# Two output tiles at a time in the middle groups of a squared-ReLU MLP

### Which function is being tuned?

```python
hn = rmsnorm(h, norm_mlp[i])
h = h + jnp.square(jax.nn.relu(hn @ mlp_w_up[i])) @ mlp_w_down[i]
```

### What was edited?

In the loop over groups 1 and 2 TensorE works on the two output tiles of a panel at once: for each k the two tiles take the high-by-high, then the low-by-high, then the high-by-low matmul in alternation, each tile in a bank of its own. Up tiles now use banks 0 to 3 and down tiles banks 4 to 7. Both tiles of a pair are signalled at the pair's last two matmuls. TensorE waits for `n_ok` ahead of the loop, since bank 7 is used in it, and for the additions of the down tiles behind it. The first and the last group stay as they were.

```diff
+        def pair_bank(base, m):
+            return bank[base + m % 4]
+
+        def pair_products(pe, base, m0, s, X, k):
+            tiles_ = [(pair_bank(base, m), panel_tile(s, k, m % 2)) for m in (m0, m0 + 1)]
+            for o, c in tiles_:
+                nc.tensor.matmul(o, wH[:, s, c], X[0][:, k, :], start=(k == 0), stop=False)
+            for o, c in tiles_:
+                nc.tensor.matmul(o, wL[:, s, c], X[0][:, k, :], start=False, stop=False)
+            return [nc.tensor.matmul(o, wH[:, s, c], X[1][:, k, :], start=False, stop=(k == KT - 1)) for o, c in tiles_]
+
+        def up_pairs_pe(pe, i, g, n0, X):
+            for m in range(0, KT, 2):
+                s = (n0 + m // 2) % 2
+                pe.wait_ge(panel_lo, n0 + 8 * g + m // 2 + 1)
+                if m >= 4:
+                    pe.wait_ge(hid_f, 8 * (GROUPS * i + g) + m - 2)
+                for k in range(KT):
+                    last = pair_products(pe, 0, m, s, X, k)
+                for t in last:
+                    t.then_inc(tile_done, 1)
+
+        def down_pairs_pe(pe, i, g, n0, Y):
+            for m in range(0, KT, 2):
+                s = (n0 + 4 + m // 2) % 2
+                pe.wait_ge(panel_lo, n0 + 8 * g + 4 + m // 2 + 1)
+                pe.wait_ge(down_read, 8 * (GROUPS * i + g) + (m - 2 if m >= 4 else 0))
+                for k in range(KT):
+                    if m == 0:
+                        pe.wait_ge(hid_lo, 8 * (GROUPS * i + g) + k + 1)
+                    last = pair_products(pe, 4, m, s, Y, k)
+                for t in last:
+                    t.then_inc(tile_done, 1)
...
-                nc.scalar.activation(hid[:, m % 2, :], bank[m % 2], ACT.Relu).then_inc(hid_f, 1)
+                nc.scalar.activation(hid[:, m % 2, :], pair_bank(0, m) if paired else bank[m % 2], ACT.Relu).then_inc(hid_f, 1)
...
-                nc.vector.tensor_tensor(acc[:, m, :], bank[4 + m % 2], acc[:, m, :], ALU.add).then_inc(down_read, 1)
+                nc.vector.tensor_tensor(acc[:, m, :], pair_bank(4, m) if paired else bank[4 + m % 2], acc[:, m, :], ALU.add).then_inc(down_read, 1)
...
             norm_pe_bc(pe, u - 1)
+            pe.wait_ge(n_ok, norms_bc(u - 1))
             with pe.Fori(1, GROUPS - 1) as g:
-                up_pe(pe, i, g, n0, u, X, Y, False)
-                down_pe(pe, i, g, n0, u, Y)
+                up_pairs_pe(pe, i, g, n0, X)
+                down_pairs_pe(pe, i, g, n0, Y)
+            pe.wait_ge(down_read, 8 * (GROUPS * i + GROUPS - 1))
             up_pe(pe, i, GROUPS - 1, n0, u, X, Y, False)
...
-                up_act(act, i, g, n0, Y, extra)
+                up_act(act, i, g, n0, Y, extra, True)
...
-                down_dve(dve, i, g, n0, u, False, extra)
+                down_dve(dve, i, g, n0, u, False, extra, True)
```

More of the change, by code:

```diff
@@ L1253, in down_pe, with up_act @@
                 last.then_inc(tile_done, 1)
-        def up_act(act, i, g, n0, Y, extra):
+        def up_act(act, i, g, n0, Y, extra, paired=False):
             for m in range(KT):
@@ L1282, in up_dve, with down_dve @@
                 nc.vector.tensor_tensor(Y[1][:, m, :], hid2[:, m % 2, :], Y[0][:, m, :].bitcast(F32), ALU.subtract).then_inc(hid_lo, 1)
-        def down_dve(dve, i, g, n0, u, last, extra):
+        def down_dve(dve, i, g, n0, u, last, extra, paired=False):
             for m in range(KT):
```

### What does the profiler show before the change?

One profiled execution on the slowest core, in us unless ns is written; L12 is line 12 of the kernel. 1 busy time (PEld: TensorE's weight loads), 2 busy tenths in 40 slices (PEclk: granted clock), 3 DMA queues, 4 the chain that ended last, 5 costly groups with the idle time before them and its releaser, 6 DMA issues.

```text
span 1658.7 us, 20213 instructions
## 1 busy us (share of the span) xinstructions
PE 1549.5 (93%) x7474; PEld 1239.4 (75%) x7474; DVE 819.4 (49%) x1183; ACT 609.3 (37%) x1017; POOL 285.2 (17%) x309
## 2 busy tenths in 40 slices
PE   6899999999976999999999898969999999999987
PEld 4777777777764888888888786845688888888876
DVE  4446555645543343443435657758554343434743
ACT  6334343434411342322223442258543232314334
POOL 4552445334500101000000211000011000000112
PEclk9999999999955999999999999968999999999998
DMA  5111111110100133222332222631222333233221
GB/s 134 52 51 46 33 25 51 29 47 25 51 26 0 64 102 102 92 94 93 101 102 76 102 76 59 144 78 26 59 90 93 102 102 101 76 101 102 80 73 51
DMA packets 145797, 120.76 MB, mean 73 GB/s; under 512 B 23585, under 2 KB 141634, under 8 KB 145730
## 3 DMA queue, kind: packets, MB, share of 16 engines
q1 hardware_dynamic: 145730, 119.86, 24.0%
HBM read 112.50 MB, written 2.10 MB: 69 GB/s over the span
## 4 chain that ended last, share of the span: by engine, by line
PE 79%; DVE 10%; issue 3%; ACT 2%; DVEq 2%; SPq 2%; POOL 2%; POOLq 1%; DMA 1%; ACTq 0%
PE psum L143 21%; PE psum L145 20%; PE psum L144 20%; PE psum L781 3%; PE psum L771 2%; PE psum L711 2%; PE psum L787 2%; DVE xScaled L980 2%; SPq L1527 1%; PE psum L712 1%; PE psum L702 1%; ACT wH L127 1%; DVE xScaled L972 1%; DVE wL L135 1%; PE psum L1609 1%
## 5 line engine op out<-in xcount | busy, mean ns | idle before, releaser
L143 PE MATMUL psum<-aH,wH 128*128 128x512 f32 x896 | 366.4, 409 | 6.0 <-DVE wL L135 4.5
L145 PE MATMUL psum<-aL,wH 128*128 128x512 f32 x896 | 350.6, 391 | 0.0
L144 PE MATMUL psum<-aH,wL 128*128 128x512 f32 x896 | 350.4, 391 | 0.0
L135 DVE TENSOR_TENSOR wL<-wRaw,wH 128x2048 fp32r<-128x2048 f32 (+1 forms) x124 | 241.8, 1954 | 146.8 <-ACT wH L127 140.7
L143 PE MATMUL psum<-bH,wH 128*128 128x512 f32 x720 | 284.0, 394 | 5.9 <-DVE bL L1143 3.3
L145 PE MATMUL psum<-bL,wH 128*128 128x512 f32 x720 | 282.1, 392 | 0.0
L144 PE MATMUL psum<-bH,wL 128*128 128x512 f32 x720 | 282.1, 392 | 0.0
L127 ACT CAST wH<-wRaw 128x2048 fp32r<-128x2048 f32 (+1 forms) x109 | 198.4, 1824 | 192.8 <-PE psum L145 191.7
L143 PEld LDWEIGHTS psum<-aH,wH 128*128 128x128 f32 x896 | 169.1, 189 | 44.4 <-issue 10.4
L145 PEld LDWEIGHTS psum<-aL,wH 128*128 128x128 f32 x896 | 168.8, 188 | 36.3
L144 PEld LDWEIGHTS psum<-aH,wL 128*128 128x128 f32 x896 | 169.4, 189 | 29.3 <-issue 0.5
(11 more groups left out here) (277 smaller groups left out, 1959.5 us busy)
## 6 DMA issues: line engine op xcount, KB each, us to landing
wRaw<-in_mlp_w_up SPq DMA_DIRECT2D x64, 512.0 KB
wRaw<-in_mlp_w_down SPq DMA_DIRECT2D x64, 512.0 KB
wRaw<-in_dn_w_in SPq DMA_DIRECT2D x32, 512.0 KB
wRaw<-in_ple_w_gate SPq DMA_DIRECT2D x16, 512.0 KB
wRaw<-in_dn_w_out SPq DMA_DIRECT2D x8, 512.0 KB
wRaw<-in_sw_w_in SPq DMA_DIRECT2D x16, 256.0 KB
wRaw<-in_sw_w_out SPq DMA_DIRECT2D x16, 256.0 KB
work<-in_x SPq DMA_DIRECT2D x4, 512.0 KB, 5.0
```

Of the source, the lines that this page charges most:

```text
L135: last = [nc.vector.tensor_tensor(o, r, h_.bitcast(F32), ALU.subtract) for o, r, h_ in zip(*([v if half is None else v[:, half * PW // 2:( ...
L143: nc.tensor.matmul(o, wh, xh, start=first, stop=False)
L144: nc.tensor.matmul(o, wl, xh, start=False, stop=False)
L145: return nc.tensor.matmul(o, wh, xl, start=False, stop=last)
```

### What were the times without the change?

| what | value |
|---|---|
| median of 3 runs | 1661.95 us (1659.86 to 1663.04) |
| span of the profiled execution | 1658.7 us |
| TensorE busy | 1549.5 us (93%) |
| weight loads busy | 1239.4 us (75%) |
| VectorE busy | 819.4 us (49%) |
| ScalarE busy | 609.3 us (37%) |
| TensorE's share of the chain that ended last | 79% |

### What was predicted before the run?

TensorE was taken to set the end in each MLP's middle groups, so only its step and pauses count. No step gain plus 4.6 us of pauses gave 1661.95 + 4.6 = 1666.5 us, 8 times in 10 between 1659 and 1669.

### Did it help?

Run time stayed within half a per cent, up by 0.31%.

| | median us | lowest to highest | runs |
|---|---|---|---|
| before | 1661.72 | 1659.86 to 1663.04 | 8 |
| changed | 1665.69 | 1662.88 to 1669.29 | 8 |

The changed kernel takes 1.0031 times as long, with a 95% interval of 1.0019 to 1.0044: it is slower by about 0.3%, 3.2 to 7.3 us by the interval.

A forecast was written before the change was run, and what follows sets the result against it.

The forecast's parts named there:

- The alternation brings nothing: In the two middle groups of each MLP, changing the bank at every matmul leaves the 0.2268 us step unchanged: no gain.
- The feared other side: A 0.22 us step on changing banks, hidden by rounding: 10.4 us less, ending at 1656 us; faster by over 0.2%: 0.16.
- The work behind a pair: Inside the loop, squaring and panel preparation bunch up, about 7 us within a pair's 10.9 us, so nothing is waited for.
- The entry pause: Before each layer's loop, TensorE waits for the copy of the broadcast bank: about 0.9 us lost.
- The exit pause: Behind each layer's loop, TensorE waits for both last additions of the down tiles: about 1.4 us lost.
- The sum: Both pauses in two layers: 2 x (0.9 + 1.4) = 4.6 us lost.

### Why was the prediction right?

The changed kernel takes 1665.69 us, where 1666.5 us was forecast and 1661.72 us measured before. The main cause is shown: two new waits of TensorE at the edges of each MLP's loop, worth 2.55 us in each of the two layers, 2.4 us of it up to the first matmul behind the loop and 0.15 us just behind that. With the alternation kept and the waits moved behind work that covers them, the stretch from the broadcast's matmul to the first matmul behind the loop went back from 177.40 to 174.99 us (174.98 before the change) and the kernel to 1.0006 times the time of before; with the waits alone in the old order of products the stretch took 177.03 us and the kernel 1.0039 times as long.

- *The alternation brings nothing.* Right. The forecast read this from the kernel before, where the matmul that changes the bank at a tile's end starts 0.23 us after its predecessor, as any other does. In the changed kernel a step takes 5.44 / 24 = 0.2267 us, against 0.2268 us before. TensorE was busy for all 100 us of a window inside the loop, at a granted clock of 1.00, both times: there was no wait that an order of products could have filled. The same 1536 matmuls took the same time in either order, within 0.02 us for the two loops once the waits were out of the way. The feared other side, a gain of some 7 ns a step hidden by the rounding of the starts, and an end at 1656 us, did not come.
- *The work behind a pair is bunched but fits.* Right. ScalarE's first ReLU behind a pair starts at 776.58 us and VectorE ends the next panel's low part at 780.92 + 2.29 = 783.21 us, 6.6 us later, where about 7 us was estimated; the next pair's first ReLU starts at 787.54 us, 10.96 us after the first, so the work is done in time.
- *The entry pause, forecast at about 0.9 us in each layer.* The cause was right, the size somewhat low: about 1.1 us. The third matmul behind the broadcast's start came at 674.49 - 673.17 = 1.32 us before and at 679.11 - 676.68 = 2.43 us after. The forecast let TensorE go on the moment the copy ended; by its own rows that is 674.81 + 0.23 - 674.26 = 0.78 us, and what it added to reach 0.9 us it does not say. In the trace TensorE went on 0.24 us behind the copy (677.74 + 0.58 = 678.32, next matmul 678.56), and its first two matmuls then took 0.55 us from start to start, not two steps of 0.23 us: 0.78 + 0.24 + 0.09 = 1.1 us.
- *The exit pause, forecast at about 1.4 us in each layer.* The cause was right and so is the size, but the terms as they are written give more: 0.43 us from the last matmul's start to the first addition, two additions of 0.69 us, less one step of 0.23 us, is 1.6 us. What the forecast leaves out is that the first addition needs only the first tile of the pair, which ends a step earlier: it started 0.43 us behind the start of that tile's last matmul (852.31 and 852.74). The two additions took 1.29 us together, and TensorE went on 0.05 us behind them. What is left of the 2.42 us beside the entry's 1.1 us is 1.3 us, and about 0.15 us more is lost behind it.
- *The sum, forecast at 4.6 us.* The two loops with their pauses lost 2.42 + 2.40 = 4.8 us, and 5.1 us with what is lost behind them. The medians differ by 3.97 us and the interval of the ratio spans 3.2 to 7.3 us, so all agree. That the forecast of 1666.5 us comes within 0.8 us of the measured median is in part luck: the runs of the changed kernel alone spread over 6.4 us, the entry's term was 0.2 us too low, and the exit's came out right only with a second step taken off for which no reason was given. The distances bear the account, not this agreement. The two profiled spans differ by 7.8 us, but 3.5 us of that had arisen by 550.86 us, ahead of the first changed line; 2.4 us of it arose where the clock fell earlier in that execution. Whether that accounts for it was not tried, and the cause of the other 1.1 us is open.

The Trainium skill ("Perfetto Trace Analysis", "Optimizing Tensor Performance", "Matmuls") advises that independent groups of matmuls rotate through banks so that their evacuation overlaps the next group's matmuls. The trace bears out the overlap and shows that it was had already: before the change the last addition started 0.20 us after the next group's first matmul, and with two banks in turn TensorE was busy for all of 700 to 800 us inside the loop. Twice as many banks had nothing left to hide, and the wait behind the loop took this overlap away at one place in each layer.

### What carries over to other kernels?

Where an engine is busy for the whole of a window and its instructions keep their count and shape, another order of them can gain only by a shorter step: look for one place in the old trace where the new order already occurs, here the bank change at a tile's end. If the step is no shorter there, what is left to forecast is what the new waits at the edges cost. A new order of buffers brings new waits with it; put each one behind work that does not touch the buffer it guards, as late as that buffer's first use allows, and not ahead of the loop or the whole group. Here that alone was worth 5.1 us, while the reordering itself was worth nothing.

### What did the runs show of the hardware?

- A 128x512 fp32r matmul with its own weight load takes 0.2267 us from start to start at a granted clock of 1.00 (2.4 GHz), in one bank or with the bank changed every time. Accumulating into the same bank twice in a row therefore costs nothing that alternating banks could save. What sets the step was not tried.
- After a pause that ScalarE's copy ended, TensorE went on 0.24 us behind the copy's recorded end (678.32 to 678.56, and with the waits alone 674.26 to 674.50). After one that VectorE's addition ended it was 0.05 us (854.03 to 854.08, and with the waits alone 849.60 to 849.65). Why the two differ was not tried.
- After a pause TensorE's steps are longer at first. Behind the exit pause the first step took 0.34 us (854.08 to 854.42) instead of 0.23 us, and some 0.15 us was lost before the old step was back (2.55 us by the longer distance, 2.42 and 2.40 us by the shorter), with the clock granted at 1.00 in the window 852 to 855. Why was not tried.
- The same unchanged code ahead of the mixer's first addition brought that addition to four times between 546.80 and 550.86 us in four profiled executions. On the chip of the experiments the kernel before ranged over 15 us, so that a cause of 0.3% stood out in a timeline's distances sooner than in the times.
